# Eight of the twelve branch sums of each layer move from VectorE to GpSimd

## The chip, the cores and the metric

The kernel runs on one core of one Trainium2 chip. The number that counts is the device time of one execution in microseconds. The core has five engines that run side by side and wait for each other on semaphores: TensorE (PE) for matrix products, with its weight loads shown apart as PEld, VectorE (DVE), ScalarE (ACT), GpSimd (POOL), and SyncE (SP), which only issues DMAs here. The median before the change is 1486.96 us of three runs, from 1486.1 to 1487.11.

## The reference

The model is a decoder trunk of two layers over 256 rows of 1024 channels. The part that matters here is the end of the token mixer: four branches of 256 channels each are projected to 1024, multiplied by a sigmoid gate of their own, and summed. The sum goes through one output projection and is added to x.

```python
h = rms_norm(x, g_mix[i])
proj = h @ w_in[i]              # inputs of all branches and the gate logits
...
ys = jnp.stack([y_s5, y_fox, y_conv, y_sb], axis=2)
gates = jax.nn.sigmoid(gate_logit.reshape(bsz, seq, N_BRANCH, D_MODEL))
merged = jnp.sum(gates * jnp.einsum("blnc,ncd->blnd", ys, w_branch[i]), axis=2)
x = x + merged @ w_out[i]
```

A feed-forward part follows in each layer: a dense SwiGLU in layer 0, and in layer 1 eight expert SwiGLUs of which each row uses two.

## The kernel before, in words

Everything is computed in float32. A weight unit of 128x2048 values is loaded by DMA into `raw`, ScalarE copies its rounded high half into `high` (`split_high`), VectorE writes the remainder into `low` (`low_of`, that is `split_low`), and TensorE makes three products for each tile: high by high, low by high, high by low (lines 1689 to 1691). Three slots of each are used in turn. A mixer has 33 units: 9 for the branches' inputs, then for each branch four units of gate logits and one of branch weights, and four of the output projection. So each unit costs VectorE one instruction of 128x2048 before TensorE can start it.

Every engine runs a program written out by hand in its own order; nothing is scheduled. VectorE's order in the mixer is the list of calls from line 1302 on: convolution taps, low halves, softmax pieces, a complex scan for the S5 branch (`Scan`: `first`, `scans`, `last`), and in layer 0 alone the doubling of a rotation table (`s5_double`), which layer 1 has built ahead during the dense part. Between these stand eight calls of `apply_gates(n, half)`, two for each branch n in the order in which the branches are finished: convolution (n = 0), forgetting attention (1), stick-breaking attention (2), S5 (3). One call treats 512 of the 1024 channels for both blocks b of 128 rows.

For each block `apply_gates` multiplies the branch rows in a PSUM bank by the gate. The gate is tanh of half the logit, which ScalarE (`gates(i)`) left in a buffer: G2 for n = 0 and 2, H for n = 1 and 3. For n = 0 the product goes to `M`, the merged rows. For the others it goes back into the buffer, and a second instruction on VectorE adds the buffer to `M` (line 1300). The semaphore `gated` counts the products, `merged` the sums.

Three others read these counts. ScalarE's `gates` for n = 3 overwrites H and so waits for the first four sums, those of n = 1. TensorE's `gates` waits for `gated` before it uses a PSUM bank again. TensorE's `turn_merged` turns the finished rows for the output projection and waits for the sums of n = 3.

GpSimd has one duty: `norm_root`, four times in the kernel, takes the sums of squares of a row in `stat`, adds them and raises them to the power -1/2, in instructions on one value per partition.

Of the kernel before, what the change touches and what calls it, by code (L numbers as in the profile page):

```python
# [19 lines left out]
ALU = mybir.AluOpType  # L20
# [120 lines left out]
def build(nc, x, consts, params, router, w_in, w_branch, w_out, ffn_w1, ffn_w3, ffn_w2, moe_w, out):  # L141
    with ExitStack() as ctx:
# [180 lines left out]
        branch = sem("branch")  # L323
        gated = sem("gated")
        merged = sem("merged")
        silu_ready = sem("silu_ready")
        g_ready = sem("g_ready")
        g_hi = sem("g_hi")
# [196 lines left out]
        @block.gpsimd  # L525
        def _(pool):
            step = Chain(pool, pool_step)

            def norm_root(r):

                for b in range(NB):
                    total, factor = stat[:, 4 + b:5 + b], stat[:, 6 + b:7 + b]
                    pool.wait_ge(squared, 4 * r + 2 * b + 1)
                    step(pool.tensor_scalar(total, stat[:, 2 * b:2 * b + 1], D * EPS, None, ALU.add))
                    pool.wait_ge(squared, 4 * r + 2 * b + 2)
                    step(pool.tensor_tensor(total, total, stat[:, 2 * b + 1:2 * b + 2], ALU.add))
                    pool.tensor_tensor(factor, total, const("power"), ALU.pow).then_inc(rms_root, 1)

            pool.wait_ge(ident_loaded, 16)
            for r in range(4):  # L540
                norm_root(r)


        @block.scalar
        def _(act):
# [69 lines left out]
            for l in range(2):  # L615
# [77 lines left out]
                def gates(i):  # L693

                    n, half = i // 2, i % 2
                    buf = (G2, H)[n % 2]
                    if n >= 2 and half == 0:

                        if n == 2:
                            act.wait_ge(gated, 16 * l + 4)  # L700
                        else:
                            act.wait_ge(merged, 12 * l + 4)
                    for b in range(NB):
                        if b == 0:
                            act.wait_ge(gate_ready, 8 * l + i + 1)
                        else:
                            wait_products(act, mix, 10 + 5 * n + 2 * half)
                        act.activation(buf[:, b, half * 512:(half + 1) * 512], bank[gate_bank(n, half, b)][:, :],
                                       ACT.Tanh, scale=0.5).then_inc(gate_tanh, 1)
# [283 lines left out]
        def _(dve):  # L993
# [178 lines left out]
            for l in range(2):  # L1172
# [108 lines left out]
                def apply_gates(n, half):  # L1281

                    buf = (G2, H)[n % 2]
                    for b in range(NB):
# [6 lines left out]
                        if n == 0:  # L1291
                            stt(M[:, b, cols], buf[:, b, cols], 1.0, bank[gate_bank(n, half, b)][:, :], ALU.add,
                                ALU.mult).then_inc(gated, 1)
                        else:
                            stt(buf[:, b, cols], buf[:, b, cols], 1.0, bank[gate_bank(n, half, b)][:, :], ALU.add,
                                ALU.mult).then_inc(gated, 1)
                            dve.wait_ge(gated, 16 * l + 4 * n + 2 * half + b + 1)
                            if n >= 2:
                                dve.wait_ge(merged, 12 * l + 4 * (n - 2) + 2 * half + b + 1)
                            tt(M[:, b, cols], M[:, b, cols], buf[:, b, cols], ALU.add).then_inc(merged, 1)  # L1300

                dve.wait_ge(taken, 13 * l + 2)
                step.mark(dve.memset(upad[:, :, 0:PAD], 0.0))
# [382 lines left out]
        def _(pe):  # L1686
# [34 lines left out]
            def turn_merged(l, half):  # L1721

                for b in range(NB):
                    pe.wait_ge(merged, 12 * l + 9 + 2 * half + b)
                    for k in range(half * KT // 2, (half + 1) * KT // 2):
                        ins = turn_tile(M, 4, k, b)
                        if b and k % 2:
                            ins.then_inc(turned, 1)
# [668 lines left out]
```

## Time and profile before

| | before |
|---|---|
| median of 3 runs | 1486.96 us |
| profiled execution | 1486.9 us |
| its span, first to last instruction | 1485.0 us |
| granted TensorE clock, mean | 0.995 of full speed |
| PE busy | 1447.5 us (97%), 7702 instructions |
| DVE busy | 1267.0 us (85%), 1546 |
| ACT busy | 919.8 us (62%), 941 |
| POOL busy | 8.5 us (1%), 28 |
| DMA | 385.81 MB, mean 260 GB/s |

Times are microseconds of one profiled execution. The span lies 1.9 us below the time of that execution. The busy figures are sums over stages that differ much: the mixer of layer 0 ends near 250 us, the dense part near 445, the mixer of layer 1 near 680, and the experts fill the rest. In a timeline row the first two numbers are start and duration, and a bracket at the end says how long the engine stood idle before it and what released it. Rows that follow each other on VectorE overlap by about 0.09 us, so the distance of two starts tells what an instruction costs, not its duration. A name such as `bank<-high,hT_hi` is the output and the inputs; G stands for G2, buffer numbers being left out.

### The profile page before, as it was taken

The numbers are of one execution on the slowest core, as the hardware profiler recorded it, in microseconds if no ns is written. First come the engines' busy times: TensorE is split into PE (matmuls) and PEld (weight loads), VectorE is DVE, ScalarE is ACT, GpSimd is POOL, SyncE is SP. The second block draws the span as 40 slices with busy tenths as digits, with TensorE's granted clock in tenths as the row PEclk, the third lists the DMA queues.
The fourth block names the chain that finished last, engine by engine and source line by source line (L and its number), as shares of the span: only waits on it lengthen the run. The fifth ranks groups of instructions, "written<-read, shape, count | busy, mean of one in ns | idle before, by whom it ended". The sixth has DMA issues, their size and how long they took to land.

```text
span 1485.0 us, 20789 instructions
## 1 busy us (share of the span) xinstructions
PE 1447.5 (97%) x7702; PEld 1223.7 (82%) x7702; DVE 1267.0 (85%) x1546; ACT 919.8 (62%) x941; POOL 8.5 (1%) x28
## 2 busy tenths in 40 slices
PE   7999989999999999999999999999999999999998
PEld 7977767999998977877788888888888888888886
DVE  7999997867456978986889999999999999999997
ACT  6654534443435756444777777777777777777774
POOL 0000000000000000000000000000000000000000
PEclk9999999999999999999999999999999999999999
DMA  7553444465554433544899999999999999999993
GB/s 269 161 168 114 142 163 149 142 205 191 192 177 142 160 124 114 170 164 176 294 373 364 359 362 344 369 365 347 362 358 354 363 354 357 357 373 365 362 367 118
DMA packets 106307, 385.81 MB, mean 260 GB/s; under 512 B 6272, under 2 KB 48512, under 8 KB 72448
## 3 DMA queue, kind: packets, MB, share of 16 engines
q1 hardware_dynamic: 106240, 384.92, 72.1%
q8 instruction: 42, 0.69, 0.2%
q14 instruction: 25, 0.20, 0.0%
HBM read 383.84 MB, written 1.05 MB: 259 GB/s over the span
## 4 chain that ended last, share of the span: by engine, by line
PE 75%; DVE 8%; ACT 2%; issue 2%; POOL 0%; POOLq 0%; DVEq 0%; ACTq 0%
PE bank L1689 23%; PE bank L1691 23%; PE bank L1690 23%; DVE low L1158 2%; PE bank L2218 1%; PE bank L2165 1%; PE bank L2197 1%; PE bank L1894 1%; DVE bu L1135 1%; DVE low L1162 1%; ACT high L553 1%; ACT H L578 1%; ACT high L561 1%; DVE hT_lo L1010 0%; DVE tmp L1113 0%
## 5 line engine op out<-in xcount | busy, mean ns | idle before, releaser
L553 ACT ACTIVATE high<-raw 128x2048 fp32r<-128x2048 f32 x99 | 189.6, 1915 | 287.4 <-PE bank L1691 282.1
L1162 DVE TENSOR_TENSOR low<-raw,high 128x2048 fp32r<-128x2048 f32 x132 | 302.3, 2292 | 38.1 <-ACT high L561 37.6
L1689 PE MATMUL bank<-high,hT_hi 128*128 128x512 f32 (+1 forms) x864 | 324.8, 376 | 6.9 <-DVE low L1158 4.0
L1162 DVE TENSOR_TENSOR low<-raw_odd,high 128x2048 fp32r<-128x2048 f32 x131 | 299.7, 2292 | 34.2 <-ACT high L561 33.7
L1691 PE MATMUL bank<-low,hT_hi 128*128 128x512 f32 (+1 forms) x864 | 317.8, 368 | 0.0
L1690 PE MATMUL bank<-high,hT_lo 128*128 128x512 f32 (+1 forms) x864 | 317.6, 368 | 0.0
L1158 DVE TENSOR_TENSOR low<-raw,high 128x2048 fp32r<-128x2048 f32 x99 | 226.0, 2288 | 80.3 <-ACT high L553 80.1
L561 ACT ACTIVATE high<-raw 128x2048 fp32r<-128x2048 f32 x132 | 252.3, 1914 | 35.0 <-PE bank L1691 35.0
L561 ACT ACTIVATE high<-raw_odd 128x2048 fp32r<-128x2048 f32 x131 | 250.3, 1914 | 26.2 <-PE bank L1691 26.2
L1689 PE MATMUL bank<-high,ys_hi 128*128 128x512 f32 x504 | 198.6, 394 | 3.5 <-DVE ys_lo L1259 3.1
L1690 PE MATMUL bank<-high,ys_lo 128*128 128x512 f32 x504 | 196.9, 391 | 0.0
L1691 PE MATMUL bank<-low,ys_hi 128*128 128x512 f32 x504 | 196.6, 390 | 0.0
L1689 PEld LDWEIGHTS bank<-high,hT_hi 128*128 128x128 f32 x864 | 163.8, 190 | 36.9 <-issue 6.5
L1691 PEld LDWEIGHTS bank<-low,hT_hi 128*128 128x128 f32 x864 | 163.6, 189 | 27.0
L1690 PEld LDWEIGHTS bank<-high,hT_lo 128*128 128x128 f32 x864 | 164.0, 190 | 24.7
L1689 PE MATMUL bank<-high,pair_hi 128*128 128x512 f32 x352 | 140.8, 400 | 0.0
L1691 PE MATMUL bank<-low,pair_hi 128*128 128x512 f32 x352 | 137.5, 391 | 0.0
L1690 PE MATMUL bank<-high,pair_lo 128*128 128x512 f32 x352 | 137.4, 390 | 0.0
L1689 PE MATMUL bank<-hT_hi,high 128*128 128x256 f32 x448 | 127.5, 285 | 3.7 <-DVE hT_lo L1010 3.7
L1690 PE MATMUL bank<-hT_hi,low 128*128 128x256 f32 x448 | 126.7, 283 | 0.0
L1691 PE MATMUL bank<-hT_lo,high 128*128 128x256 f32 x448 | 126.7, 283 | 0.0
L1689 PEld LDWEIGHTS bank<-high,ys_hi 128*128 128x128 f32 x504 | 94.8, 188 | 24.4 <-DVE ys_lo L1259 4.0
(292 smaller groups left out, 1785.2 us busy)
## 6 DMA issues: line engine op xcount, KB each, us to landing
raw<-moe_w_dram SPq DMA_DIRECT2D x132, 1024.0 KB, 4.9
raw_odd<-moe_w_dram SPq DMA_DIRECT2D x132, 1024.0 KB, 5.0
raw<-w_in_dram SPq DMA_DIRECT2D x50, 1024.0 KB, 5.2
raw<-ffn_w_dram SPq DMA_DIRECT2D x33, 1024.0 KB, 5.1
raw<-w_branch_dram SPq DMA_DIRECT2D x8, 1024.0 KB, 4.9
raw<-w_out_dram SPq DMA_DIRECT2D x8, 1024.0 KB, 4.9
X<-x_dram SPq DMA_DIRECT2D x2, 512.0 KB, 4.1
out_dram<-X SPq DMA_DIRECT2D x4, 256.0 KB, 3.1
```

The lines of the kernel that those rows point to most:

```text
L553: act.activation(high[:, s, :], raw[:, s, :], ACT.Copy).then_inc(hi_ready[s], 1)
L561: act.activation(high[:, kind, :], (raw, raw_odd)[odd][:, kind, :], ACT.Copy).then_inc(moe_hi[kind], 1)
L578: act.activation(H[:, b, cols], X[:, b, cols], ACT.Square, accum_out=stat[:, 2 * b + half:2 * b + half + 1]).then_inc(squared, 1)
L1135: step.mark(dve.tensor_tensor_scan(bu[:, self.t0 + a, ri, :], mag, self.q[2 * ri][:, a, :], 0.0, ALU.mult, ALU.add))
L1158: tt(low[:, s, :], raw[:, s, :], high[:, s, :].bitcast(F32), ALU.subtract).then_inc(lo_ready[s], 1)
L1162: tt(low[:, kind, :], (raw, raw_odd)[odd][:, kind, :], high[:, kind, :].bitcast(F32), ALU.subtract).then_inc(moe_lo[kind], 1)
L1689: pe.matmul(dst, w[0], m[0], start=start, stop=False, skip_group_check=True)
L1690: pe.matmul(dst, w[1], m[0], start=False, stop=False, skip_group_check=True)
L1691: return pe.matmul(dst, w[0], m[1], start=False, stop=stop, skip_group_check=True)
L1894: mm = lambda o, a, c, st, sp_: pe.matmul(o, a, c, start=st, stop=sp_, skip_group_check=True)
L2165: ins = pe.matmul(bank[to][:, k % 2 * SEQ:(k % 2 + 1) * SEQ], h_parts[part][:, b, k * P:(k + 1) * P], picks[:, b, :], start=(b + part == 0 ...
L2197: ins = pe.matmul(bank[to][:, b * DB:(b + 1) * DB], back[:, b * P:(b + 1) * P], y_parts[part][:, bass.ds(i * DB, DB)], start=(part == 0), ...
```

## The change

The eight sums of n = 1 and n = 2 of a layer are issued by GpSimd, in a function `merge(l, n)` between its two calls of `norm_root`, and count a semaphore of their own, `merged_early`. Each waits for its own gate product, and those of n = 2 also for the sum of n = 1 in the same place. VectorE keeps the four sums of n = 3, which now wait for `merged_early` and count `merged`; ScalarE's wait and TensorE's wait follow the new counts.

```diff
--- before.py
+++ after.py
@@ -323,6 +323,7 @@
         branch = sem("branch")
         gated = sem("gated")
         merged = sem("merged")
+        merged_early = sem("merged_early")
         silu_ready = sem("silu_ready")
         g_ready = sem("g_ready")
         g_hi = sem("g_hi")
@@ -536,9 +537,23 @@
                     step(pool.tensor_tensor(total, total, stat[:, 2 * b + 1:2 * b + 2], ALU.add))
                     pool.tensor_tensor(factor, total, const("power"), ALU.pow).then_inc(rms_root, 1)
 
+            def merge(l, n):
+
+                buf = (G2, H)[n % 2]
+                for half in range(2):
+                    for b in range(NB):
+                        cols = slice(half * 512, (half + 1) * 512)
+                        pool.wait_ge(gated, 16 * l + 4 * n + 2 * half + b + 1)
+                        if n >= 2:
+                            pool.wait_ge(merged_early, 8 * l + 2 * half + b + 1)
+                        pool.tensor_tensor(M[:, b, cols], M[:, b, cols], buf[:, b, cols], ALU.add).then_inc(merged_early, 1)
+
             pool.wait_ge(ident_loaded, 16)
-            for r in range(4):
-                norm_root(r)
+            for l in range(2):
+                norm_root(2 * l)
+                merge(l, 1)
+                merge(l, 2)
+                norm_root(2 * l + 1)
 
 
         @block.scalar
@@ -699,7 +714,7 @@
                         if n == 2:
                             act.wait_ge(gated, 16 * l + 4)
                         else:
-                            act.wait_ge(merged, 12 * l + 4)
+                            act.wait_ge(merged_early, 8 * l + 4)
                     for b in range(NB):
                         if b == 0:
                             act.wait_ge(gate_ready, 8 * l + i + 1)
@@ -1294,10 +1309,10 @@
                         else:
                             stt(buf[:, b, cols], buf[:, b, cols], 1.0, bank[gate_bank(n, half, b)][:, :], ALU.add,
                                 ALU.mult).then_inc(gated, 1)
-                            dve.wait_ge(gated, 16 * l + 4 * n + 2 * half + b + 1)
-                            if n >= 2:
-                                dve.wait_ge(merged, 12 * l + 4 * (n - 2) + 2 * half + b + 1)
-                            tt(M[:, b, cols], M[:, b, cols], buf[:, b, cols], ALU.add).then_inc(merged, 1)
+                            if n == 3:
+                                dve.wait_ge(gated, 16 * l + 4 * n + 2 * half + b + 1)
+                                dve.wait_ge(merged_early, 8 * l + 4 + 2 * half + b + 1)
+                                tt(M[:, b, cols], M[:, b, cols], buf[:, b, cols], ALU.add).then_inc(merged, 1)
 
                 dve.wait_ge(taken, 13 * l + 2)
                 step.mark(dve.memset(upad[:, :, 0:PAD], 0.0))
@@ -1721,7 +1736,7 @@
             def turn_merged(l, half):
 
                 for b in range(NB):
-                    pe.wait_ge(merged, 12 * l + 9 + 2 * half + b)
+                    pe.wait_ge(merged, 4 * l + 1 + 2 * half + b)
                     for k in range(half * KT // 2, (half + 1) * KT // 2):
                         ins = turn_tile(M, 4, k, b)
                         if b and k % 2:
```

VectorE, from the second half of n = 2 to the first gate of n = 3, before the change. L1158 is a low half, L1429 the last step of the S5 branch, L1259 its low operand:

```order
L1295 SCALAR_TENSOR_TENSOR G<-G,bank 128x512 [waits gate_tanh,branch]
L1300 TENSOR_TENSOR M<-M,G 128x512 [waits merged,gated]
L1295 SCALAR_TENSOR_TENSOR G<-G,bank 128x512 [waits gate_tanh,used2]
L1300 TENSOR_TENSOR M<-M,G 128x512 [waits merged,gated]
L1158 TENSOR_TENSOR low<-raw,high 128x2048 [waits hi_ready1]
L1158 TENSOR_TENSOR low<-raw,high 128x2048 [waits hi_ready2]
L1429 SCALAR_TENSOR_TENSOR ca<-cs,tmp 128x512 [waits gelu_out,glu_tanh]
L1259 SCALAR_TENSOR_TENSOR ys_lo<-ca,ys_hi 128x512 [waits ys_high]
L1295 SCALAR_TENSOR_TENSOR H<-H,bank 128x512 [waits gate_tanh,branch]
```

The same place after the change (L1310 is the gate product, L1173 the low half, L1444 and L1274 the S5 steps):

```order
L1310 SCALAR_TENSOR_TENSOR G<-G,bank 128x512 [waits gate_tanh,branch]
L1310 SCALAR_TENSOR_TENSOR G<-G,bank 128x512 [waits gate_tanh,used2]
L1173 TENSOR_TENSOR low<-raw,high 128x2048 [waits hi_ready1]
L1173 TENSOR_TENSOR low<-raw,high 128x2048 [waits hi_ready2]
L1444 SCALAR_TENSOR_TENSOR ca<-cs,tmp 128x512 [waits gelu_out,glu_tanh]
L1274 SCALAR_TENSOR_TENSOR ys_lo<-ca,ys_hi 128x512 [waits ys_high]
L1310 SCALAR_TENSOR_TENSOR H<-H,bank 128x512 [waits gate_tanh,branch]
```

The two sums are gone from between and behind the gate products, so the gate products stand next to each other; the order of the rest is as before.

GpSimd, from the second row block of the first RMSNorm of layer 0 on, before the change:

```order
L534 TENSOR_SCALAR stat<-stat 128x1 [waits squared]
L536 TENSOR_TENSOR stat<-stat 128x1 [waits squared,pool_step]
L537 TENSOR_TENSOR stat<-stat,C 128x1 [waits pool_step]
L534 TENSOR_SCALAR stat<-stat 128x1 [waits squared]
L536 TENSOR_TENSOR stat<-stat 128x1 [waits squared,pool_step]
L537 TENSOR_TENSOR stat<-stat,C 128x1 [waits pool_step]
L534 TENSOR_SCALAR stat<-stat 128x1 [waits squared]
```

The same place after it. H holds the gated rows of n = 1, G those of n = 2:

```order
L535 TENSOR_SCALAR stat<-stat 128x1 [waits squared]
L537 TENSOR_TENSOR stat<-stat 128x1 [waits squared,pool_step]
L538 TENSOR_TENSOR stat<-stat,C 128x1 [waits pool_step]
L549 TENSOR_TENSOR M<-M,H 128x512 [waits gated] x4
L549 TENSOR_TENSOR M<-M,G 128x512 [waits merged_early,gated] x4
L535 TENSOR_SCALAR stat<-stat 128x1 [waits squared]
L537 TENSOR_TENSOR stat<-stat 128x1 [waits squared,pool_step]
```

Eight sums of 128x512 stand between the first and the second RMSNorm of the layer, in the order half, then block.

## Rows read from the trace of the kernel before

**Rows 1.** The page's chain that ended last: share of the span by engine.

```profile
PE 75%; DVE 8%; ACT 2%; issue 2%; POOL 0%; POOLq 0%; DVEq 0%; ACTq 0%
```

**Rows 2.** Line 1300: count, min/median/max ns, first and last start us.

```profile
L1300 DVE TENSOR_TENSOR M<-M,H x16: 691/692/693, 156.5 to 655.4; 128x512 f32<-128x512 f32 x16
L1300 DVE TENSOR_TENSOR M<-M,G x8: 691/692/693, 201.9 to 641.7; 128x512 f32<-128x512 f32 x8
```

**Rows 3.** VectorE's timeline, layer 0: start, duration us, line, operation, count, idle before.

```profile
118.13 1.28 DVE L1292 SCALAR_TENSOR_TENSOR M<-G,bank 128x512 f32<-128x512 f32 x2
119.33 0.69 DVE L1113 TENSOR_TENSOR tmp<-rot_c,bu 128x512 f32<-128x512 f32 x1
...
155.74 0.68 DVE L1295 SCALAR_TENSOR_TENSOR H<-H,bank 128x512 f32<-128x512 f32 x1
156.46 0.69 DVE L1300 TENSOR_TENSOR M<-M,H 128x512 f32<-128x512 f32 x1
157.06 0.68 DVE L1295 SCALAR_TENSOR_TENSOR H<-H,bank 128x512 f32<-128x512 f32 x1
...
158.39 0.55 DVE L1278 SCALAR_TENSOR_TENSOR sc<-bank,sc 128x384 f32<-128x384 f32 x1
158.97 0.56 DVE L1279 TENSOR_TENSOR sc<-sc,C 128x384 f32<-128x384 f32 x1
...
167.56 0.42 DVE L1087 TENSOR_TENSOR tmp<-rot_s,s5p 128x256 f32<-128x256 f32 x1
...
203.86 2.28 DVE L1158 TENSOR_TENSOR low<-raw,high 128x2048 fp32r<-128x2048 f32 x1
206.06 0.87 DVE L1415 SCALAR_TENSOR_TENSOR tmp<-uT,PR,bank 128x256 f32<-128x256 f32 x2
...
214.21 4.49 DVE L1158 TENSOR_TENSOR low<-raw,high 128x2048 fp32r<-128x2048 f32 x2
218.62 0.69 DVE L1429 SCALAR_TENSOR_TENSOR ca<-cs,tmp 128x512 f32<-128x512 f32 x1
220.00 0.69 DVE L1259 SCALAR_TENSOR_TENSOR ys_lo<-ca,ys_hi 128x512 fp32r<-128x512 f32 x1 [0.70 <-ACT ys_hi L748]
```

**Rows 4.** TensorE's timeline at its waits, layers 0 and 1.

```profile
197.55 0.80 PE L1689 MATMUL bank<-high,hT_hi 128*128 128x512 f32 x1 [3.22 <-DVE low L1158]
198.14 0.63 PE L1690 MATMUL bank<-high,hT_lo 128*128 128x512 f32 x1
...
200.99 0.39 PE L1691 MATMUL bank<-low,hT_hi 128*128 128x512 f32 x1
...
206.20 0.50 PE L1689 MATMUL bank<-high,hT_hi 128*128 128x512 f32 x1 [0.41 <-DVE low L1158]
...
220.75 0.50 PE L1689 MATMUL bank<-high,ys_hi 128*128 128x512 f32 x1 [1.58 <-DVE ys_lo L1259]
...
634.28 0.50 PE L1689 MATMUL bank<-high,hT_hi 128*128 128x512 f32 x1 [0.35 <-DVE low L1158]
...
648.83 0.50 PE L1689 MATMUL bank<-high,ys_hi 128*128 128x512 f32 x1 [1.56 <-DVE ys_lo L1259]
```

**Rows 5.** Windows: length, busy us of each engine, granted clock, DMA share, GB/s.

```profile
143.00:194.00 51.00, 49.17 (x246) 39.32 (x244) 50.22 (x72) 23.70 (x25) 0.00 (x0) 1.00 0.37 124
...
198.00:201.00 3.00, 3.00 (x9) 2.27 (x9) 2.90 (x6) 0.00 (x0) 0.00 (x0) 0.53 0.81 224
```

**Rows 6.** ScalarE's timeline: the tanh of the fourth branch's first half.

```profile
206.71 1.06 ACT L708 ACTIVATE H<-bank 128x512 f32<-128x512 f32 x2
```

**Rows 7.** GpSimd's timeline: the sum of two row totals, twice.

```profile
7.94 0.29 POOL L536 TENSOR_TENSOR stat<-stat 128x1 f32<-128x1 f32 x1
...
254.26 0.19 POOL L536 TENSOR_TENSOR stat<-stat 128x1 f32<-128x1 f32 x1 [0.19 <-ACT H L578]
```

**Rows 8.** VectorE's timeline: the row scaling beside those two.

```profile
7.69 0.88 DVE L1003 TENSOR_SCALAR H<-X,stat 128x512 f32<-128x512 f32 x2 [3.34 <-POOL stat L537]
...
253.91 0.88 DVE L1003 TENSOR_SCALAR H<-X,stat 128x512 f32<-128x512 f32 x2 [0.60 <-POOL stat L537]
```

## The prediction

> **What bounds the kernel now.** I read the chain of waits first. TensorE holds 75% of it and VectorE 8% [rows 1], so time is worth something only where TensorE stands still for the engine that is relieved, VectorE. Next I read the line that is moved: 24 sums of 0.69 us, 16 adding H and 8 adding G2 [rows 2]. Eight H rows (fourth branch) stay; the other eight and the G2 rows, 16 in all, eight in each layer, go to GpSimd.
>
> Then VectorE's timeline in layer 0. From 143 to 194 us VectorE is busy 50.2 of 51 us and TensorE 49.2 [rows 5]: two full engines side by side. Which of them leads is seen in TensorE's own rows [rows 4]: the brackets say how long it stood still and for whom. In layer 0 it waits 3.22 us at 197.55 and 0.41 at 206.20 for the low half of a weight unit, and 1.58 at 220.75 for the fourth branch's low operand, always for VectorE. In layer 1 the same places cost it only 0.35 (634.28) and 1.56 (648.83), because the rotation table isn't built there. After the 3.22 us wait the granted clock is 0.53 from 198 to 201 us [rows 5], about the lower level of 1.2 GHz, and a product takes 0.63 us, until 0.39 is back at 200.99 [rows 4].
>
> **What the change removes.** A call for the first branch has two gate instructions and no sum: it starts at 118.13 and the next instruction at 119.33, 1.20 us later. A call for the second starts at 155.74 and what follows it at 158.39, 2.65 us later [rows 3]. So a call loses 2.65 - 1.20 = 1.45 us: two sums, and the waits on the gate just written. Four such calls stand in a layer: 4 x 1.45 = 5.8 us of VectorE per layer, if nothing else on it gets longer.
>
> **What that is worth at most.** In layer 0, unit 25 is wanted at 194.33 (197.55 less 3.22). Two calls lie ahead of it, 2.9 us, so TensorE would wait 0.3 and start 2.9 earlier. A third call lies ahead of 206.20, where 4.35 us are then gained: the wait after 197.55 and the slow products behind it go with it, so TensorE keeps up. The fourth call lies ahead of 220.75; TensorE's own limit there is its idle time, 3.22 + 0.41 + 1.58, plus some 7 slow products at 0.24 us each too long [rows 4], nearly 7 us. VectorE's 5.8 is less and counts. In layer 1 TensorE's idle time is the limit: 0.35 + 1.56 = 1.9 us. At most, then, 5.8 + 1.9 = 7.7 us. The stages behind start from the merged rows and shift with them.
>
> **What it adds.** Each sum now waits on GpSimd for its gate, and inside GpSimd's queue for the sum ahead of it. Behind them stands only the row-norm arithmetic of the next RMSNorm, long after. Two readers could come too early. ScalarE's tanh of the fourth branch overwrites H and waits for four sums of the second branch; it starts at 206.71 [rows 6], nearly 40 us after the gates of that branch are done (167.56 [rows 3]). VectorE's sums of the fourth branch wait for those of the third, whose gates end at 214.21, and come after 220.00 [rows 3]: 6 us for two sums. TensorE's wait counts only the sums that VectorE keeps. So the new waits cost nothing, unless a GpSimd sum takes over 3 us.
>
> What GpSimd needs for 128x512 stands in no row. From below I bound it by VectorE's own 0.69 us [rows 2], from above by VectorE's 128x2048 at 2.28 us [rows 3], four times the elements. I take 1.25 us, the geometric mean of the two; 0.2 of it is what GpSimd needs for one element [rows 7]. That alone is hidden. What may not be hidden is SBUF access. The trace has one hint: a GpSimd sum of one element took 0.29 us at 7.94, with VectorE's row scaling (7.69 to 8.57) beside it, and 0.19 us at 254.26 beside the same kind of pair [rows 7, 8]. The first fell inside an instruction of the pair, the second about at the seam of its two. One row is thin evidence that GpSimd waits out a VectorE instruction and slips in at the next seam; a long GpSimd sum would then hold VectorE up in turn. That is a cost from zero (they run side by side) up to both sums of a call in full.
>
> From the trace, the rule of exclusion has 0.10 us for it and nothing against it. The Trainium skill, SBUF — State Buffer, Who interferes with whom, says that a VectorE instruction with two SBUF inputs and a GpSimd instruction that reads SBUF contend, and that whichever starts first blocks the other entirely. By that rule the sum below is the one that holds; without it the 7.7 us stand.
>
> **The sum with exclusion.** A GpSimd sum starts 0.1 us after its gate and holds the access from 0.3 to 1.35 us. VectorE's second gate reads PSUM and one SBUF tensor and runs on to 0.6 [rows 3]. If two-input work follows, it is held 0.75 us. The second GpSimd sum gets in behind VectorE's next instruction and holds the one after for 1.05 us. Per layer:
> - second branch, first half: followed by a PSUM-reading instruction (158.39), a two-input one (158.97) and the same pair again [rows 3]. Held 0.2, then 1.05 less 0.55 of cover: 0.7 in all.
> - second branch, second half: followed by table or scan products, all two-input. 0.75 + 1.05 = 1.8.
> - third branch, first half: a low half follows (203.86), then PSUM readers for 0.87 (206.06) [rows 3]. 0.75 + 0.2 = 0.95.
> - third branch, second half: two low halves follow (214.21) [rows 3]. 1.8.
>
> That is 5.25 us lost against 5.8 gained: 0.55 us per layer. In layer 0 it all lies on VectorE's path (TensorE's 3.22 us wait stays near 2.8, and the slow products with it); in layer 1 0.55 is below the 1.9 limit. Together 1.1 us. The profiled execution took 1486.9 us (its span of 1485.0 and 1.9 around it), the median of the runs 1486.96, so no correction is due: 1486.9 - 1.1 = 1485.8 us. At the lower end for a GpSimd sum, 0.69, holding 0.49: lost per layer 0 + 0.7 + 0.2 + 0.7 = 1.6, gain 4.2 in layer 0 and the full 1.9 in layer 1, 1480.8 us. At the upper end, 2.28, holding 2.08: held 1.8 and 2.08, in all 13.6 per layer, 7.8 worse than before, 1502.5 us. I hold the long end unlikely and take 1483 to 1489 as this case's own range.
>
> The Trainium skill, GPSIMD Engine Reference, Elementwise — side-by-side cycle accounting, has the 128x2048 add at 2293 ns on VectorE and 4497 ns on GpSimd, 1.96 times. An estimate by that page is 0.69 x 1.96 = 1.35 us a sum; by it the sum above would lose 6.05 per layer and end at 1487.4 us.
>
> **Rivals.**
> - *They run side by side.* No held row, VectorE's two-input rows stay at 0.69 and 2.28 us, gain 5.8 + 1.9: 1486.9 - 7.7 = 1479.2 us. For it: at 254.26 nothing was delayed, and VectorE's scaling pair took 0.88 both times beside GpSimd's rows [rows 8]. Against it: 7.94.
> - *GpSimd takes both sums of a call in one go* before VectorE gets in. Then VectorE is held from 0.6 to 2.6 us after three of the calls and from 1.15 to 2.6 after the first: 3 x 2.0 + 1.45 = 7.45 us, 1.65 worse per layer. In layer 0 it is VectorE's path; in layer 1 VectorE leads at the end too. 1486.9 + 3.3 = 1490.2 us, slower. It decides from the point where a sum costs VectorE more than the 0.725 us that its removal gives. For it: two sums wait in GpSimd's queue with nothing between them. Against it: VectorE's next instruction is always waiting as well.
> - *The relief is hidden anyway.* Layer 1 has only 0.35 and 1.56 us to give, and if layer 0's fourth-branch chain through ScalarE took the rest, 2 us remained at most: 1485 us. Against it: that chain starts from VectorE's own rows, which all move up.
>
> **How the numbers follow.** Exclusion, taking turns: 0.45, the likeliest, 1485.8 us. Side by side: 0.33, 1479.2. Both in one go: 0.19, 1490.2. Hidden: 0.03. A measurement of this kernel tells some 0.2% (3 us) from no change. Faster: 0.33 and a quarter of the first case (short GpSimd sums), 0.44. Slower: 0.6 of the third case and a tenth of the first, 0.16. Same: 0.40. The range reaches from just under the second case to a little above the third, 1478.5 to 1491.0: it leaves out the long-sum ends of two cases.
>
> **What the profile of the changed kernel would show.** The line of the GpSimd sums: its mean, and whether it is one figure (side by side) or spread over a factor of two (exclusion). VectorE's rows right behind the gates of the second and third branch: 0.69 and 2.28 us as before, or some lengthened or started late. The waits of TensorE at the three places: 3.22, 0.41 and 1.58 shrunk to about 0.3, 0 and 0 without exclusion; 2.8 and nearly the same with it. The granted clock behind the first one: 1.0 if that wait shrinks. I would be wrong in the mechanism if VectorE's idle time, not its instruction times, took up the gain, or if a wait on merged_early stood in the list of waits; and wrong in size if GpSimd's sum were below 0.9 or above 1.6 us.

## The result, and the profile after

| | median of the runs, us | runs | profiled execution: time, span | mean clock of it |
|---|---|---|---|---|
| before | 1486.44 (1485.15 to 1487.15) | 10 | 1486.9, 1485.0 | 0.995 |
| after | 1489.85 (1485.61 to 1490.39) | 10 | 1489.62, 1487.7 | 0.993 |

The ratio is 1.0018 with a 95% interval of 1.001 to 1.0027: slower by 3.4 us. That lies inside the range I gave (to 1491.0), but on the wrong side: I had forecast 1485.8 and gave "slower" 0.16.

The GpSimd sums first. Their line in the profile after, as count, min/median/max ns, first and last start:

```profile
L549 POOL TENSOR_TENSOR M<-M,H x8: 1292/1388/1749, 156.6 to 600.0; 128x512 f32<-128x512 f32 x8
L549 POOL TENSOR_TENSOR M<-M,G x8: 1278/2313/3342, 201.7 to 642.7; 128x512 f32<-128x512 f32 x8
```

The shortest took 1.28 us (I had estimated 1.25), the longest 3.34: spread over more than a factor of two, which I had named as the sign of exclusion. No instruction is listed as waiting for them.

VectorE's timeline after, layer 0, is the answer to [rows 3] (line 1295 is now 1310, 1158 is 1173, 1415 is 1430, 1259 is 1274; columns as there):

```profile
155.84 1.28 DVE L1310 SCALAR_TENSOR_TENSOR H<-H,bank 128x512 f32<-128x512 f32 x2
...
157.62 0.68 DVE L1294 TENSOR_TENSOR sc<-sc,C 128x384 f32<-128x384 f32 x1
...
158.81 1.07 DVE L1294 TENSOR_TENSOR sc<-sc,C 128x384 f32<-128x384 f32 x1
...
165.41 1.14 DVE L1102 TENSOR_TENSOR tmp<-rot_s,s5p 128x256 f32<-128x256 f32 x1
166.47 1.51 DVE L1103 TENSOR_TENSOR tmp<-rot_c,s5p 128x256 f32<-128x256 f32 x1
...
200.89 1.28 DVE L1310 SCALAR_TENSOR_TENSOR G<-G,bank 128x512 f32<-128x512 f32 x2
202.08 3.00 DVE L1173 TENSOR_TENSOR low<-raw,high 128x2048 fp32r<-128x2048 f32 x1
206.90 0.87 DVE L1430 SCALAR_TENSOR_TENSOR tmp<-uT,PR,bank 128x256 f32<-128x256 f32 x2 [1.82 <-PE bank L1997]
...
213.61 6.29 DVE L1173 TENSOR_TENSOR low<-raw,high 128x2048 fp32r<-128x2048 f32 x2
...
221.19 0.69 DVE L1274 SCALAR_TENSOR_TENSOR ys_lo<-ca,ys_hi 128x512 fp32r<-128x512 f32 x1 [0.69 <-ACT ys_hi L763]
```

The gates of a call now stand back to back (x2, 1.28 us), and behind each call the two-input rows are longer. Held time, against the same row at its normal length: first call 0.12 + 0.51 = 0.63 us (0.56 is normal); second 1.14 + 1.51 against 2 x 0.42, 1.81; third 3.00 against 2.28, 0.72; fourth 6.29 against 4.49, 1.80. The prediction had 0.7, 1.8, 0.95 and 1.8.

Up to 205 us VectorE is ahead of before: line 1173's third-call row ends at 205.08, where before line 1415 could start at 206.06 [rows 3]. Then it waits 1.82 us for TensorE, which it never did before at that place. TensorE's own timeline after shows why; it answers to [rows 4]:

```profile
197.22 0.80 PE L1704 MATMUL bank<-high,hT_hi 128*128 128x512 f32 x1 [2.79 <-DVE low L1173]
197.81 0.63 PE L1705 MATMUL bank<-high,hT_lo 128*128 128x512 f32 x1
...
203.63 0.39 PE L1704 MATMUL bank<-high,hT_hi 128*128 128x512 f32 x1
...
205.76 1.07 PE L1997 MATMUL bank<-bu,CTt 128*32 128x256 f32 x16
...
221.93 0.50 PE L1704 MATMUL bank<-high,ys_hi 128*128 128x512 f32 x1 [1.90 <-DVE ys_lo L1274]
...
650.22 0.52 PE L1704 MATMUL bank<-high,ys_hi 128*128 128x512 f32 x1 [1.92 <-DVE ys_lo L1274]
...
653.09 0.63 PE L1705 MATMUL bank<-high,ys_lo 128*128 128x512 f32 x1
```

The wait is 2.79 us, as forecast (2.8), but some 14 products behind it take 0.63 us, where before it was 7, and the full clock is back at 203.63 instead of 200.99. In layer 1, behind the 1.92 us wait, eight products are slow that were fast before. The windows of the profile after (length, busy us of PE, PEld, DVE, ACT, POOL, granted clock, DMA share, GB/s) say it in one column, against [rows 5]:

```profile
198.00:201.00 3.00, 3.00 (x9) 2.33 (x8) 2.90 (x6) 0.00 (x0) 0.00 (x0) 0.50 0.93 273
201.00:204.00 3.00, 3.00 (x10) 2.34 (x9) 3.00 (x3) 0.00 (x0) 2.35 (x2) 0.60 0.19 76
650.00:654.00 4.00, 3.79 (x10) 2.96 (x11) 1.23 (x3) 2.21 (x3) 0.00 (x0) 0.57 0.59 237
```

and the same later stretches of before:

```profile
201.00:204.00 3.00, 3.00 (x15) 2.48 (x14) 2.93 (x6) 0.00 (x0) 0.00 (x0) 1.00 0.31 126
650.00:654.00 4.00, 4.00 (x20) 3.28 (x19) 3.38 (x6) 0.82 (x2) 0.00 (x0) 1.00 0.37 145
```

The chain of the page after has PE at 80% and DVE at 4%, where [rows 1] had 75% and 8%: the end is now set more by TensorE, not by a GpSimd sum.

```profile
PE 80%; DVE 4%; ACT 2%; issue 1%; POOL 0%; POOLq 0%; DVEq 0%; ACTq 0%
```

Theory 1, ahead of the experiments: the lengthened two-input rows eat nearly all that is freed (as predicted), and the 3.4 us come from TensorE's clock. Theory 2: VectorE's held time alone makes the loss, and the clock is a bystander. A third theory was that the 7.7 us I had called the most were never to be had.

### The profile page after: what moved, and what is told of

Read it like the earlier page. It is cut to its first block, busy times and chain, and to the rows that moved or that the text cites. A ratio compares the mean times of both kernels' runs of the same rounds, so it can differ in the third digit from the quotient of the medians.

```text
span 1487.7 us, 20789 instructions
## 1 busy us (share of the span) xinstructions
PE 1452.1 (98%) x7702; PEld 1227.0 (82%) x7702; DVE 1266.3 (85%) x1530; ACT 920.1 (62%) x941; POOL 38.3 (3%) x44
## 4 chain that ended last, share of the span: by engine, by line
PE 80%; DVE 4%; ACT 2%; issue 1%; POOL 0%; POOLq 0%; DVEq 0%; ACTq 0%
PE bank L1704 25%; PE bank L1705 24%; PE bank L1706 24%; PE bank L2233 1%; PE bank L2180 1%; DVE low L1173 1%; PE bank L2212 1%; PE bank L1909 1%; DVE low L1177 1%; ACT high L568 1%; ACT H L593 1%; ACT high L576 1%; DVE hT_lo L1025 0%; PE bank L1969 0%; PE bank L1874 0%
## 5 line engine op out<-in xcount | busy, mean ns | idle before, releaser
L1173 DVE TENSOR_TENSOR low<-raw,high 128x2048 fp32r<-128x2048 f32 x99 | 231.0, 2338 | 80.4 <-ACT high L568 80.1
```

Of the source, the lines that this page charges most:

```text
L1173: tt(low[:, s, :], raw[:, s, :], high[:, s, :].bitcast(F32), ALU.subtract).then_inc(lo_ready[s], 1)
```

## The experiments

Each kernel is the changed one with the edit shown, unless it says before. Where sums are left out or moved, the counts in the waits follow and are not shown.

**Without the sums.** Left out: the sums of the second and third branch into the merged rows; ScalarE's wait counts gates instead.

```
 norm_root(2 * l)
-merge(l, 1)
-merge(l, 2)
 norm_root(2 * l + 1)
```

> The sums of the second and third branch are left out, on GpSimd and on VectorE alike; everything else is as after the change, and no wait for them is left. It measures what the removal is worth when nothing comes in its place. Theory 1 (the sums hold VectorE up about as long as their removal frees it, and the rest of the loss is TensorE at its lower clock level after longer waits) and theory 2 (the whole loss is VectorE held up) both expect the 7.7 us of the prediction's sum: 1479.2 us, TensorE's waits of 3.22, 0.41 and 1.58 us in layer 0 shrunk to 0.4 or less and the granted clock at 1.0 behind them. The rival that the relief is hidden anyway expects 1485 us or more.

Measured: 1479.03 us (1477.83 to 1479.62), ratio 0.9949 (0.9934 to 0.9964) to before, 7.7 us. TensorE's wait of 2.79 us is down to this row:

```profile
194.66 0.50 PE L1701 MATMUL bank<-high,hT_hi 128*128 128x512 f32 x1 [0.32 <-DVE low L1171]
```

So the total of the prize was right to 0.1 us, and the "hidden anyway" rival falls. (The second wait is 0.47 us where 0.4 or less was expected; the third is gone.) By the rows, layer 1 gave less than I had counted; the part on the prediction has the figures.

**GpSimd writes, and reads nothing.** Left out: the sums; GpSimd stores zeros in their place, with every wait and semaphore kept.

```
-pool.tensor_tensor(M[:, b, cols], M[:, b, cols], buf[:, b, cols], ALU.add).then_inc(merged_early, 1)
+pool.memset(M[:, b, cols], 0.0).then_inc(merged_early, 1)
```

> As after the change, but each of the 16 GpSimd instructions writes zeros to the same rows of M instead of adding to them: same waits, same counts, nothing read from SBUF. So the merged rows lack the first three branches. If it is the reading of two tensors that keeps VectorE's two-input instructions waiting, all VectorE rows are at 0.69 and 2.28 us again and the time is that of the kernel without sums, 1479 to 1480 us. If any GpSimd instruction on SBUF does it, or the waits and the semaphore do, it stays at 1485 to 1490 us with lengthened rows behind the gates.

Measured: 1479.56 us, ratio 0.9956 (0.9941 to 0.9971). Its GpSimd timeline, and VectorE's beside the first pair:

```profile
156.78 1.12 POOL L549 MEMSET M<- 128x512 f32 x2 [147.86 <-DVE H L1310]
...
158.89 0.56 DVE L1294 TENSOR_TENSOR sc<-sc,C 128x384 f32<-128x384 f32 x1
```

0.56 us per store, and the VectorE row that took 1.07 us beside a sum takes 0.56. Neither the new semaphore nor a busy GpSimd costs anything. The Trainium skill, SBUF — State Buffer, Who interferes with whom, says that VectorE with two SBUF inputs contends with a GpSimd instruction that reads SBUF and not with one that only writes it; these rows agree (0.56 us beside the store, 1.07 beside the sum).

**One read instead of two.** Left out: the sum's second operand; GpSimd copies the branch over the merged rows.

```
-pool.tensor_tensor(M[:, b, cols], M[:, b, cols], buf[:, b, cols], ALU.add).then_inc(merged_early, 1)
+pool.tensor_copy(M[:, b, cols], buf[:, b, cols]).then_inc(merged_early, 1)
```

> As after the change, but each GpSimd instruction copies the gated rows into M (one tensor read instead of two), so the sums of the first branches are lost. If one read is enough for the exclusion, VectorE's two-input rows behind the gates are lengthened again, by the copy's own duration (I guess 0.6 to 1.0 us where a sum took 1.1), and the time is 1481 to 1487 us. If only a GpSimd instruction with two reads excludes, it is the 1479 us of the write-only kernel.

Measured: 1480.91 us, ratio 0.9961 (0.9945 to 0.9976), at the lower edge of the 1481 to 1487 expected with exclusion. Its VectorE and GpSimd rows at the fourth call:

```profile
208.98 3.23 POOL L549 COPY M<-G 128x512 f32<-128x512 f32 x2 [5.93 <-DVE G L1310]
...
209.43 4.92 DVE L1173 TENSOR_TENSOR low<-raw,high 128x2048 fp32r<-128x2048 f32 x2
```

A copy alone takes 0.6 us (1.21 for the unobstructed pair at 156.79); this pair takes 3.23 because the second one waits until a 2.2 us low half is over, and VectorE loses 0.43 there (4.92 against 4.49) instead of 1.80. One read is enough for the exclusion. What it costs goes with the length of the GpSimd instruction: 0.43 us for a pair of 0.6 us copies, 1.80 for a pair of 1.28 us sums. My guess of 0.6 to 1.0 us was too high.

**TensorE kept busy in its waits: after and before.** The same edit in both kernels: 12 products of no use in layer 0 and 8 in each layer, in places where TensorE waits for VectorE. `keep_busy(5, 12)` issues 12 products of the `masks` tile into bank 5. TensorE's wait for `glu_tanh` is new, too: until then ScalarE still reads bank 5.

```
 gates(3, 0, 0)
+if l == 0:
+    keep_busy(5, 12)
 ...
 gates(3, 1, 1)
+pe.wait_ge(glu_tanh, l + 1)
+keep_busy(5, 8)
 branch_rows(3)
```

> The kernel after the change, with 12 short products on TensorE into the free bank 5 before unit 25 in layer 0 (2.3 us of its 2.79 us wait) and 8 before the fourth branch's projection in both layers (1.5 of 1.90 and 1.92 us). They fit into waits and add no work to the path. Theory 1: the granted clock stays at 1.0 behind the three waits, 14 and 8 slow products are gone, about 1.6 us in layer 1 and what VectorE leaves of 2.8 us in layer 0: 1486.0 to 1487.2 us. Theory 2: nothing but VectorE counts, 1489 to 1490 us as after.

> The kernel before with the same short products in the same places. Its slow stretch after the 3.22 us wait (7 products, 1.4 us) goes, but VectorE's low half of unit 26 ends at 206.14 and is then the next to be waited for, 0.41 us less 1.4: theory 1 expects a gain of 0 to 0.5 us, 1486.0 to 1486.9 us. Theory 2: no difference. With the run of the changed kernel that has the same filling it compares the two at one clock: theory 1 expects them within 0.7 us of each other, theory 2 3 us apart.

Measured: after, filled, 1486.24 us (1485.07 to 1487.4), ratio 1.0 (0.9991 to 1.0009); before, filled, 1486.51 (1485.28 to 1487.4), ratio 0.9998 (0.9989 to 1.0007). TensorE's timeline of the filled changed kernel at the first place:

```profile
194.38 2.27 PE L1822 MATMUL bank<-masks 128*128 128x384 f32 x12
197.29 0.50 PE L1704 MATMUL bank<-high,hT_hi 128*128 128x512 f32 x1 [0.64 <-DVE low L1173]
197.63 0.40 PE L1705 MATMUL bank<-high,hT_lo 128*128 128x512 f32 x1
```

The wanted product starts at 197.29, no earlier than the 197.22 of after, and what follows runs at 0.40 us and not at 0.63. VectorE's held rows are all still there (3.01 and 6.29 us). Filling takes 3.6 us off after's first median (2.8 off its second, below) and nothing off before (0.2, within the runs' spread), and the two filled kernels are equal. Theory 2, by which the loss stays with the held rows, falls, and theory 1 holds for the changed kernel.

Two limits. The experiment fills three places at once and does not price each, and the filled kernel was timed beside before, not beside the changed one: its ratio of 0.9991 to 1.0009 lies under the changed kernel's 1.001 to 1.0027 and just overlaps the 1.0003 to 1.0023 of the second measurement, below. And the two filled kernels are not quite at one clock, as I had meant them to be. The profile of before, filled, has a slow stretch of its own in layer 0, at a place where before had none:

```profile
206.79 0.50 PE L1689 MATMUL bank<-high,hT_hi 128*128 128x512 f32 x1 [1.91 <-DVE low L1158]
...
207.87 0.63 PE L1690 MATMUL bank<-high,hT_lo 128*128 128x512 f32 x1
...
221.20 1.58 PE L1807 MATMUL bank<-masks 128*128 128x384 f32 x8
222.61 0.39 PE L1689 MATMUL bank<-high,ys_hi 128*128 128x512 f32 x1
```

With the first wait filled TensorE is done earlier and waits 1.91 us for the next low half instead of 0.41. Seven slow products follow, TensorE comes late to the 8 fillers, and these are then work on the path: the fourth branch's product starts some 1.3 us later than its operand allows (220.59 for the operand; in before the product follows 0.75 behind it). So "nothing off before" is a net of gain and loss, and the equality of the two filled kernels is weaker evidence than the changed kernel's own difference with and without filling.

**Half of the sums on GpSimd.** First halves only (shown), and in a second kernel second halves only; VectorE keeps the rest.

```
-for half in range(2):
+for half in (0,):
```

> Only the first halves' sums (of the second and the third branch) are made on GpSimd; those of the second halves stay on VectorE as before. No filling. In the changed kernel the first halves had 0.63 us held against 1.45 freed, and 0.72 held plus about 0.2 for a sum that met an idle VectorE: the theory of turns expects 0.8 + 0.5 = 1.3 us less per layer, together 2.6: 1484.1 us, give or take one slow stretch of 1.5. Were the cost the same wherever the sums stand, half of the change would give half of its 3.4 us: 1488.4 us.

> The other part: only the second halves' sums on GpSimd, where two-input work follows at once. Held 1.81 and 1.8 us against 1.45 freed each: 0.7 us more per layer on VectorE, and longer waits of TensorE with slow products behind them. The theory of turns and clock expects 1488 to 1490.5 us; a cost that is the same at every place expects 1488.4 us, as for the first halves.

Measured: first halves 1485.55 us, ratio 0.9993 (0.9984 to 1.0002); second halves 1490.03, ratio 1.0025 (1.0016 to 1.0035). They are far from equal. The second halves came as expected. The first halves are only 0.9 us faster than the before beside them (1486.45) where 2.6 were expected, 1.3 in each layer: the rows below show 1.34 us in layer 0 and 0.14 in layer 1. By rows, the first-half call of the third branch holds VectorE only 0.92 us, since behind one low half come instructions that read PSUM (first-halves kernel):

```profile
201.63 3.01 DVE L1174 TENSOR_TENSOR low<-raw,high 128x2048 fp32r<-128x2048 f32 x1
204.56 0.86 DVE L1435 SCALAR_TENSOR_TENSOR tmp<-uT,PR,bank 128x256 f32<-128x256 f32 x2
205.46 0.88 DVE L1438 TENSOR_TENSOR tmp<-tmp 128x512 f32<-128x512 f32 x1
...
218.68 0.69 DVE L1275 SCALAR_TENSOR_TENSOR ys_lo<-ca,ys_hi 128x512 fp32r<-128x512 f32 x1 [0.69 <-ACT ys_hi L764]
```

Its fourth-branch low operand starts at 218.68, 1.32 us before the 220.00 of [rows 3]; the working gives 2.9 freed less 0.7 and 0.95, 1.25. A second-half call frees 1.45 and costs 1.8.

**The second-half sums of the third branch late.** They are made on VectorE behind its last operand for TensorE, where it waits for the fourth branch's products anyway. The second branch's second half is back on VectorE in place, the first halves stay on GpSimd. Once with all fillers, once with the 12 alone, once with none; and the late sums alone, in the kernel before, with no GpSimd sum.

```
 ys_split(3, ca[:, :, :], 0.25)
+for b in range(NB):
+    dve.wait_ge(gated, 16 * l + 10 + b + 1)
+    dve.wait_ge(merged, 8 * l + b + 1)
+    tt(M[:, b, 512:1024], M[:, b, 512:1024], G2[:, b, 512:1024], ALU.add).then_inc(merged, 1)
 apply_gates(3, 0)
```

> A version meant to beat both: GpSimd sums the first halves, VectorE the second branch's second half in place, and the third branch's second half only behind the fourth branch's low operand, where VectorE waits 1.75 us for TensorE in any case. With the filling of the earlier run. Layer 0: 0.8 + 0.5 + 1.45 = 2.8 us less; layer 1: limited by TensorE's 1.9 us of idle time. Together 4.7: 1482.0 us, 1481 to 1483.5. If instead the sums behind the low operand delay the fourth branch's gates, the gain is 1.45 less per layer, 1485 us.

> The late version without the 8 short products ahead of the fourth branch's projection; the 12 at unit 25 in layer 0 stay. In the late version TensorE reached that place at 217.93, the low operand was ready at 218.2, and the 8 products kept TensorE until 219.34: they had become work on the path, about 1.2 us in each layer. Without them 1483.7 - 2.4 = 1481.3 us, 1480.5 to 1482.3. If they were still hidden, 1483.7 as before.

> The late version with no filling at all, to tell what the 12 products at unit 25 are worth. TensorE then waits about 2.5 us there, and the clock theory expects a slow stretch of 7 to 14 products behind it in most executions, 1.4 to 2.8 us, of which VectorE's low half of unit 26 hides 1.2: 1481.3 to 1483 us, and a spread over the executions as the kernels without filling have it. If the clock didn't matter: the same as with the 12 products.

> The kernel before, with one thing changed and no sum on GpSimd: VectorE makes the third branch's two second-half sums behind the fourth branch's low operand instead of behind their gates, in both layers. They leave VectorE's path for its 1.75 us of idle time: 1.45 us per layer, of which layer 1 can use up to 1.56. Expected 1486.5 - 2.9 = 1483.6 us, 1482.8 to 1485, faster than the change made with GpSimd. If the place of the sums didn't matter it would be the kernel before, 1486.5.

| | median, us | ratio to before (95%) |
|---|---|---|
| late, all fillers | 1483.71 | 0.9983 (0.9974 to 0.9992) |
| late, 12 fillers | 1482.53 | 0.9971 (0.996 to 0.9981) |
| late, no filler | 1481.9 | 0.9971 (0.9959 to 0.9983) |
| before, late sums only | 1483.99 | 0.9983 (0.9974 to 0.9992) |

The first missed its 1482.0 (1481 to 1483.5). Its TensorE timeline shows the eight fillers as work on the path, since VectorE is no longer late there:

```profile
217.93 1.58 PE L1831 MATMUL bank<-masks 128*128 128x384 f32 x8
219.34 0.39 PE L1713 MATMUL bank<-high,ys_hi 128*128 128x512 f32 x1
```

No idle time stands in brackets: 1.4 us from filler to wanted product. Without them 1.2 us came back, where 2.4 were expected: 1482.53 misses 1480.5 to 1482.3. In the rows the two layers do come out 1.14 and 1.13 us shorter, but behind the mixer this profile takes 1.1 us longer than that of the filled kernel and has seven slow products at 705 us, where the other has none. The last two lie inside what was expected. The 12 in layer 0 are worth nothing that can be measured in this kernel. The late sums themselves, in the kernel with no filler, are covered:

```profile
218.36 1.29 DVE L1454 TENSOR_TENSOR M<-M,G 128x512 f32<-128x512 f32 x2
220.19 0.69 DVE L1311 SCALAR_TENSOR_TENSOR H<-H,bank 128x512 f32<-128x512 f32 x1 [0.54 <-PE bank L1715]
```

VectorE still waits 0.54 us for TensorE behind them. This kernel, some 4 us faster than before (ratio 0.9971), beats both; 2.6 us of that are the late sums alone, with no second engine in it.

**The changed kernel again, unaltered**, to see whether the slow stretches belong to it or to one execution.

> The changed kernel again, unaltered, with new executions of the kernel before beside it. What is open: whether the longer stretches at the lower clock (14 slow products instead of 7 in layer 0, 8 in layer 1 where there were none) belong to the changed kernel or to the one execution that was profiled. Theory 1 (the lengthened VectorE instructions move TensorE's waits so that its clock is lower for longer): the median comes again 2 to 4 us above before (1488.5 to 1490.5 us), the mean granted clock of its runs lies about 0.002 under before's 0.9965, and the new profile shows again more than 7 slow products after the wait in layer 0 or some after the wait in layer 1. Rival (luck of the executions): the median comes within 1 us of before, at 1486 to 1487 us, with the same mean clock as before.

Measured: 1489.03 us (1485.54 to 1492.38, 12 runs), beside before at 1487.04; ratio 1.0013 (1.0003 to 1.0023). Slower again, by 2 us, the least of the 2 to 4 expected. In its profile (span 1487.8) the stretch behind 198 us is not there, and that in layer 1 is:

```profile
197.38 0.50 PE L1704 MATMUL bank<-high,hT_hi 128*128 128x512 f32 x1 [1.17 <-DVE low L1173]
...
220.38 0.50 PE L1704 MATMUL bank<-high,ys_hi 128*128 128x512 f32 x1 [1.91 <-DVE ys_lo L1274]
...
648.63 0.50 PE L1704 MATMUL bank<-high,ys_hi 128*128 128x512 f32 x1 [1.90 <-DVE ys_lo L1274]
...
651.07 0.63 PE L1705 MATMUL bank<-high,ys_lo 128*128 128x512 f32 x1
```

Here TensorE had lost its time earlier, so it came later to the wait, which is 1.17 us. The window of this profile in which it was lost, columns as above:

```profile
150.00:155.00 5.00, 5.00 (x24) 3.88 (x25) 4.86 (x9) 3.88 (x7) 0.00 (x0) 0.66 0.66 210
```

This profile has one more loss, which the sums can't explain. From a product at the start of the experts to the last products of the kernel it takes 761.46 us:

```profile
717.56 1.12 PE L2180 MATMUL bank<-picks,h_parts 128*128 128x256 f32 x8
...
1479.02 2.09 PE L2212 MATMUL bank<-y_parts,back 128*128 128x256 f32 x16
```

Before takes 759.69 for the same (716.16 to 1475.85), the first profile of after 759.73, and the other eleven profiles lie between 759.6 and 759.8. The lag of 1.8 us builds up evenly over the stretch, with the granted clock at 1.00 and no wait of TensorE to show for it. Its cause stays open; it belongs to this execution and not to the change.

## Why the prediction was wrong, by its own steps

Both profiles of the changed kernel let the layers be measured apart from each other: from VectorE's first gate of the second branch (155.74 in [rows 3]) to TensorE's first product of the fourth branch's rows (220.75 in [rows 4]), and from there to the residual sum behind it. The starts in layer 1 that the table needs beside those shown, for after:

```profile
589.62 1.28 DVE L1310 SCALAR_TENSOR_TENSOR H<-H,bank 128x512 f32<-128x512 f32 x2
...
681.88 2.47 DVE L1461 TENSOR_TENSOR X<-X,bank 128x512 f32<-128x512 f32 x4
```

and for before:

```profile
588.44 0.68 DVE L1295 SCALAR_TENSOR_TENSOR H<-H,bank 128x512 f32<-128x512 f32 x1
...
678.91 2.47 DVE L1446 TENSOR_TENSOR X<-X,bank 128x512 f32<-128x512 f32 x4
```

Each cell is the difference of two such starts, in us:

| | layer 0, to that product | layer 1, to it | layer 1, from it to the sum |
|---|---|---|---|
| before | 65.01 | 60.39 | 30.08 |
| after | 66.09 | 60.60 | 31.66 |
| after again | 64.35 | 60.60 | 31.65 |
| after, filled | 64.38 | 60.60 | 30.11 |
| first halves | 63.67 | 60.25 | 30.12 |
| second halves | 65.72 | 61.08 | 31.67 |

**The size of the prize: right in all, with some luck in its parts.** 7.7 us forecast, 7.7 measured without the sums. Measured as in the table, that kernel gains 5.80 us in layer 0 (59.21 against 65.01) as forecast, but 1.59 in layer 1 (58.80 against 60.39) where I had added TensorE's two waits to 1.9. The rest comes from behind the mixer, where nothing was changed.

**Exclusion and taking turns: right,** in its order too. GpSimd's second sum gets in behind exactly one VectorE instruction, and each of the four calls came within 0.1 us of its price, but for the third at 0.72 against 0.95 in layer 0, where I had counted 0.2 for a sum that met a PSUM reader. With filled waits it came to 0.73 + 0.19, so even that 0.95 stands where TensorE does not hold VectorE up. The exclusive lock that the Trainium skill, SBUF — State Buffer, Who interferes with whom, states is what the 3.34 us sum shows, 1.28 of work and the rest waiting for a low half. The estimate by the ratio in the Trainium skill, GPSIMD Engine Reference, Elementwise — side-by-side cycle accounting, was 1.35 us a sum; the trace has 1.28. "Both in one go" did not happen; that its 1490.2 us was nearest to the result is luck: it would have put one long hold of 2.0 us on the second call and 1.45 on the first, and they show a hold of 0.72 on one row, then 1.09 on the next, and 0.63 in all.

**Layer 0: right where no slow stretch falls into it.** Forecast -0.55 us; 64.35 and 64.38 against 65.01 are -0.66 and -0.63.

**"In layer 1 0.55 is below the 1.9 limit": wrong.** The table has +0.21 three times over. I added freed and held time over a layer and compared the sum with TensorE's total idle time. But a wait gives only what is gained ahead of it. Ahead of the fourth call VectorE soon runs into TensorE; its timeline in layer 1 after:

```profile
635.18 0.87 DVE L1430 SCALAR_TENSOR_TENSOR tmp<-uT,PR,bank 128x256 f32<-128x256 f32 x2 [0.95 <-PE bank L1997]
...
641.88 6.29 DVE L1173 TENSOR_TENSOR low<-raw,high 128x2048 fp32r<-128x2048 f32 x2
```

It stands still 0.95 us, and line 1430 starts 45.56 us behind the first gate, where before line 1415 did so after 45.70: only 0.14 us of the gain is left. Then comes the fourth call, which by my own figures frees 1.45 and holds 1.8: +0.35. -0.14 + 0.35 = +0.21. So one sign that I had set down for a wrong mechanism did come true in part: in front of this wait VectorE's idle time took up the gain. The halves confirm it: first halves only give -0.14, second halves only 0.35 twice, +0.69. Layer 0 and layer 1 together are then -0.66 + 0.21, about -0.45 us in place of the -1.1 forecast. Filled after against filled before has -0.3, with the limit named above.

**"And the slow products with it" (stay as they are): wrong, and the larger miss.** I took the clock of one profile for fixed wherever the wait stays nearly the same. Three observations, from shown to less so:

- Behind the fourth branch's wait in layer 1, 1.56 us in before and in the first-halves kernel, no product is slow; at 1.90 to 1.92 us (after, after again, second halves) eight or so are, and the way to the residual sum is 1.6 us longer each time (last column). With the wait filled it is 30.11 again. So the 0.35 us by which the fourth call makes that wait longer comes with 1.6 us more through the clock. In layer 0 the same wait of 1.9 us was followed by slow products only in the second-halves kernel and not in either profile of after: it makes them likely, not certain. (The filled kernel before had them behind its 1.91 us wait.)
- The stretch behind 197 us had 14 slow products in after, none in after again. What it costs in after is 66.09 less 64.35, 1.7 us. It is not the wait alone that decides: the kernel before with late sums has a wait of 3.23 us there, as [rows 4] has 3.22, and 14 slow products against 7. The first-halves kernel and the late one without filler, the same up to that place, both wait 2.42 us there: none slow in the first, seven in the second. Why one and not the other stays open.
- Over all runs the mean granted clock is 0.9966 in 84 executions of before and 0.9951 in 22 of after. 0.0015 of 1487 us is 2.2 us. At 0.994 or less stand 11 of the 22 (median 1490.1 us) and none of the 84.

The sum for the profiled execution: 0.1 us late at the first gate, +1.08 in layer 0 (-0.66 and 1.7 of clock), +0.21 and +1.58 in layer 1 make 2.97 at the residual sum (681.88 against 678.91); 0.27 comes back behind it, and 2.7 is the difference of the spans. In the second profile 1.8 us arise in the experts, as shown above, where nothing was changed; of the 2.8 us between the spans only about half stand at the residual sum. The seven executions of after at 0.997 or more have a median of 1487.2 against 1485.9 for the 44 of before: 1.3 us that neither the rows of the two layers nor so coarse a mean clock explains. The eight filled executions of after at that clock have 1485.8, so filling removes this part as well, whatever it is. What is shown is that filling the waits removes the loss, and that in each of three profiles one stretch of 1.6 us comes with the longer wait in layer 1; how the rest falls on places differs from execution to execution.

The new waits cost nothing, as forecast: no row waits for a GpSimd sum. Of the sign that I had set down, "the granted clock behind the first one: 1.0 if that wait shrinks", the other half should have been priced: what if it doesn't shrink and another one grows.

## What to carry to other kernels

Work moved from VectorE to GpSimd is paid for by the reads of the GpSimd instruction against what stands behind it on VectorE: a sum of 1.28 us is cheap in front of instructions that read PSUM (0.6 to 0.9 us for two) and dearer than what it frees (1.8 against 1.45) in front of two-input work. Sum gains and losses in order of time, and cut the gain at every wait for the other engine; a loss behind the last cut counts in full. Where a wait of TensorE grows by a few tenths, allow for a slower clock behind it, here 1.6 us, and look first for a place on the same engine where the work is covered: that alone gave 2.6 us, more than the second engine did.

## What the runs showed of the hardware that I had not expected

- GpSimd: a store of 128x512 takes 0.56 us and holds nothing up; a copy 0.6 us, a sum 1.28 us. VectorE needs 0.69 us for the sum, so the ratio is 1.86.
- Taking turns is strict in all four calls of both layers: VectorE's waiting instruction gets in between two GpSimd sums, however long it is. That is why a pair of sums lasts 4.57 us beside low halves and 2.87 beside short rows; GpSimd's timeline after:

```profile
156.60 2.87 POOL L549 TENSOR_TENSOR M<-M,H 128x512 f32<-128x512 f32 x2 [147.52 <-DVE H L1310]
...
213.17 4.57 POOL L549 TENSOR_TENSOR M<-M,G 128x512 f32<-128x512 f32 x2 [6.95 <-DVE G L1310]
```

- The same wait of 3.2 us was followed by 7 slow products in one kernel and by 14 in another, with all work ahead of it equal; and a kernel's executions differ by the place at which such a stretch falls (near 150, 198, 650 or 710 us).
